# Local attention on one core: TensorE's order of scores, transposes and values, unit by unit or pair by pair

### Which function is being tuned?

```python
s_band = jnp.einsum('bqhgd,bkhd->bhgqk', qi, kb).astype(jnp.float32) * scale
s_band = jnp.where(mask, s_band, NEG_INF)
s_ctx = jnp.einsum('bqhgd,bkhd->bhgqk', qi, k_c).astype(jnp.float32) * scale
return sink_attend([s_ctx, s_band], [v_c, vb], sink_l)   # softmax with a sink column, times values
...
y_x = (o_x * jax.nn.silu(gate_x)) @ w_out
```

### Which lines change?

TensorE's loop goes in steps of two units. What was written in place becomes three functions: `score(u)`, `turn(u)` (the transposes) and `attend(w)` (the values of pair w). In an even step the scores of units `step` and `step + 1` go together, then the transposes of units `step - 3` and `step - 2`, then the values of pair `step // 2 - 2`. Every wait, bank and instruction is the same; the lists of the other engines are not touched. Against the order before, the scores of unit `step + 1` and the transposes of unit `step - 3` change places, in the 14 steps from 4 to 30.

```diff
-            for step in range(U + LAG + 1):
+            for step in range(0, U + LAG + 1, 2):
                 if step == 2:
                     for n in gates.following(3):
                         gates.matmuls(pe, 3, n)
-                if step < U:
-                    u = step
...
-                if step == LAG:
+                for u in (step, step + 1):
+                    if u < U:
+                        score(u)
+                if step == 2:
                     values_open(pe)
...
+                for u in (step - LAG, step + 1 - LAG):
+                    if 0 <= u < U:
+                        turn(u)
+                if step >= 4:
+                    attend(step // 2 - 2)
```

The waits inside `turn`, as they were:

```diff
+            def turn(u):
+                s = units[u][1]
+                for q in range(NX):
+                    pe.wait_ge(normed.sem, normed.at(at(u, q)))
+                    if u >= 1:
+                        pe.wait_ge(copied.sem, copied.at(at(u - 1, q)))
+                    for kt in keys(s):
+                        last = nc.tensor.transpose(ps[4 + q][:, kt * P:(kt + 1) * P],
...
+                    last.then_inc(turned.sem, turned.one())
```

More of the change, by code:

```diff
@@ L1499, in _, with score, attend @@
         def _(pe):
+            def score(u):
+                h, s = units[u]
+                first = keys(s)[0] * P
+                if u >= 2:
+                    pe.wait_ge(maxed.sem, maxed.at(u - 1))
+                for q in range(NX):
+                    lhsT, rhs = score_of(h, s, q)
+                    nc.tensor.matmul(scores(u, q)[:, first:KEYS], lhsT, rhs[:, first:KEYS], start=True, stop=True) \
+                        .then_inc(scored.sem, scored.one())
+            def turn(u):
+                s = units[u][1]
+                for q in range(NX):
+                    pe.wait_ge(normed.sem, normed.at(at(u, q)))
[3 more added lines that the diff above has]
+                        last = nc.tensor.transpose(ps[4 + q][:, kt * P:(kt + 1) * P],
+                                                   probs[:, u % BUFS, q, kt * P:(kt + 1) * P], m.ident[:, :])
+                    last.then_inc(turned.sem, turned.one())
+            def attend(w):
+                u = 2 * w + 1
+                pe.wait_ge(copied.sem, copied.at(at(u, NX - 1)))
+                if w >= 2:
+                    pe.wait_ge(taken.sem, taken.at(w - 1))
+                for kt in keys(units[u][1]):
+                    for i in range(2):
+                        u_i = 2 * w + i
+                        h, s = units[u_i]
+                        last = nc.tensor.matmul(ps[6 + w % 2][64 * i:64 * (i + 1), 0:N], v_of(h, kt),
+                                                probsT[:, u_i % 4, kt, :], start=kt == keys(s)[0], stop=kt == NT - 1)
+                last.then_inc(outed.sem, outed.one())
             scores_open(pe)
-            for step in range(U + LAG + 1):
+            for step in range(0, U + LAG + 1, 2):
                 if step == 2:
@@ L1515, in _ @@
-                if step == LAG:
-                    values_open(pe)
[L1517 to L1540, removed]
+                for u in (step, step + 1):
+                    if u < U:
+                        score(u)
```

### What does the profiler show before the change?

The page is one execution under the profiler, slowest core; times in us unless marked ns, Lnnn a source line. Parts: engine busy times, 40 slices in busy tenths (PEclk is TensorE's granted clock), DMA queues, the critical chain, the costliest instruction groups (busy, mean ns, idle before and its releaser), DMA issues.

```text
span 1829.7 us, 18873 instructions
## 1 busy us (share of the span) xinstructions
PE 1785.3 (98%) x7085; PEld 1005.5 (55%) x7085; DVE 923.4 (50%) x2175; ACT 433.0 (24%) x1041; POOL 81.0 (4%) x94
## 2 busy tenths in 40 slices
PE   6999999999999999999999999999999999999997
PEld 2675564458555644583446745788754344344432
DVE  4876678876888665769974143353441001000001
ACT  2221342102863222212123232122021111111111
POOL 0000001000001000006410000000010000000000
PEclk9999999999999999999999999999999999999999
DMA  9545103361104243410222511443659999999993
GB/s 402 211 174 205 69 24 138 104 252 60 79 1 175 99 160 122 177 69 24 75 85 100 184 46 40 173 184 138 246 231 406 427 427 428 428 428 428 428 428 157
DMA packets 31401, 367.61 MB, mean 201 GB/s; under 512 B 3675, under 2 KB 3788, under 8 KB 6348
## 3 DMA queue, kind: packets, MB, share of 16 engines
q1 hardware_dynamic: 31308, 366.36, 50.2%
HBM read 365.26 MB, written 1.09 MB: 200 GB/s over the span
## 4 chain that ended last, share of the span: by engine, by line
PE 61%; DVE 5%; issue 1%; ACT 0%; POOL 0%; DVEq 0%; POOLq 0%; ACTq 0%
PE bank L3694 12%; PE bank L2459 8%; PE bank L3731 6%; PE bank L1115 5%; PE bank L3715 3%; PE bank L3669 3%; PE bank L1233 3%; PE bank L2994 2%; PE bank L1869 2%; PE bank L1691 2%; PE bank L3500 2%; PE bank L1381 1%; PE bank L2748 1%; PE bank L1403 1%; PE bank L3320 1%
## 5 line engine op out<-in xcount | busy, mean ns | idle before, releaser
L426 DVE SCALAR_TENSOR_TENSOR product<-slot,cond_rows 128x1024 f32<-128x1024 f32 x160 | 199.2, 1245 | 19.0 <-DMA slot<-panels_dram 13.2
L2459 PE MATMUL bank<-hT,slot 128*128 128x512 f32 (+1 forms) x448 | 168.9, 531 | 0.0
L3771 DVE SCALAR_TENSOR_TENSOR hT<-hT,bank 128x512 f32<-128x512 f32 x16 | 11.0, 687 | 259.8 <-ACT hT L3806 259.8
L2459 PEld LDWEIGHTS bank<-hT,slot 128*128 128x128 f32 x448 | 83.4, 190 | 70.5 <-issue 67.4
L1115 PE MATMUL bank<-hT,slot 128*128 128x256 f32 x448 | 100.6, 379 | 0.4 <-DVE open_o L1138 0.4
L3731 PE MATMUL bank<-slot,hT 128*64 128x512 f32 x256 | 92.1, 596 | 0.0
L3694 PE MATMUL bank<-slot,scratch 128*64 128x512 f32 x256 | 90.6, 592 | 0.0
L1115 PEld LDWEIGHTS bank<-hT,slot 128*128 128x128 f32 x448 | 84.2, 190 | 11.7 <-DVE open_o L1138 0.8
L2241 PE MATMUL bank<-slot,hT 128*128 128x512 f32 x192 | 82.7, 592 | 0.0
L3731 PE MATMUL bank<-late_slots,hT 128*64 128x512 f32 x208 | 70.8, 595 | 1.0 <-ACT hT L3810 1.0
L3694 PE MATMUL bank<-late_slots,scratch 128*64 128x512 f32 x208 | 69.9, 592 | 0.0
(11 more groups left out here) (508 smaller groups left out, 3211.5 us busy)
## 6 DMA issues: line engine op xcount, KB each, us to landing
slot<-panels_dram SPq DMA_DIRECT2D x91, 2048.0 KB, 9.8
late_slots<-panels_dram SPq DMA_DIRECT2D x40, 2048.0 KB, 20.2
slot<-panels_dram SPq DMA_DIRECT2D x40, 1024.0 KB, 5.2
branch_slot<-panels_dram SPq DMA_DIRECT2D x9, 2048.0 KB, 23.0
mod_slot<-panels_dram SPq DMA_DIRECT2D x4, 2048.0 KB, 15.6
slot<-panels_dram SPq DMA_DIRECT2D x4, 1536.0 KB, 6.4
gate_rows_all<-gate_rows_dram SPq DMA_DIRECT2D x4, 1024.0 KB, 4.6
slot<-panels_dram SPq DMA_DIRECT2D x2, 1280.0 KB, 19.1
```

What stands on the lines that cost most here:

```text
L426: last = m.nc.vector.scalar_tensor_tensor(out=m.product[:], in0=m.slot(panel)[:, c * D:(c + 1) * D], scalar=1.0, in1=m.cond_rows[:, s, :], ...
L2459: last = nc.tensor.matmul(bank(g)[:, tokens], m.slot(i)[:, k * 512 + g % 4 * P:k * 512 + (g % 4 + 1) * P], m.hT[:, k, tokens], start=k == ...
```

### What were the times without the change?

| | |
|---|---|
| median of three runs | 1831.67 us (1830.61 to 1832.22) |
| the profiled execution | 1831.45 us, its span 1829.7 us |
| TensorE matmul busy | 1785.3 us (98%) |
| VectorE busy | 923.4 us (50%) |
| ScalarE busy | 433.0 us (24%) |
| GpSimd busy | 81.0 us (4%) |
| HBM | 200 GB/s over the span |

### Did it help?

About level: a run takes 0.17% more time than it did.

The changed kernel took 1835.01 us, the median of 22 runs (1832.46 to 1836.36), against 1831.51 us (22 runs, 1829.04 to 1832.41) of the kernel before, run beside it. The ratio is 1.0017, with a 95% interval from 1.0011 to 1.0024: slower by 2.0 to 4.4 us of 1831.5. The forecast was 1836.1 us in a range from 1832.9 to 1838.5.

A forecast was written before the change was run, and what follows sets the result against it. TensorE was taken to bound the kernel; net of 0.35 us saved per step, bank waits cost six steps 0.46, seven 0.23 and the first 0, so 4.4 us more: 1836.1 us, range 1832.9 to 1838.5.

The forecast's parts named there:

- What bounds: In a 9.50 us period of four units TensorE is busy throughout and bounds; VectorE 8.50, ScalarE 8.25.
- Changes of kind, 0.35 us a step: TensorE switching between scores, transposes, values: pairing saves 0.20 on scores, 0.15 on transposes per step, 4.9 us over 14 steps.
- The bank, T8 then T4: Large unit's transposes (T8), then small's (T4): T4 waits for ScalarE's copy, values (A) 2.26 after T8, net loss 0.46.
- The bank, T4 then T8: Small unit's transposes (T4), then large's (T8): T8 waits for ScalarE's copy, values (A) 2.03 after T4, net loss 0.23.
- The first step at nothing: First swapped step (units 1 and 2) costs 0: ScalarE's copies there already start late, behind exponentials.
- The end as it is: Function's end already has large then small transposes in a row, 2.35 us to the values; forecast to stay so.
- ScalarE and S at nothing: ScalarE's exponentials cost nothing, being 0.5 us ahead; scores (S) waiting for VectorE to read earlier scores also cost nothing.
- The sum: Whole kernel: six steps at 0.46, seven at 0.23, the first at 0, giving 4.4 us more, 1836.1 us.
- The first (only the changes of kind): Second transposes of each step never wait for the bank; the 4.9 us saved stay, 1826.8 us; chance 6%.
- The second (half of the loss is taken up): TensorE idle time behind the stretch, or shorter starts after waits, leaves about 2 us: 1833.7 us; chance 11%.
- The third (ScalarE late): Exponentials slip ahead of the copy TensorE needs; seven small-then-large steps lose up to 0.72 each, 1841.1 us; chance 8%.

The follow-up runs named there:

- the own bank: The changed order with small units' transposes in a bank of their own and a pair's values sharing one, against the kernel before: 1830.39 us against 1831.42, ratio 0.999.
- the half alone: New order only in the seven steps with small scores, old order elsewhere, against the kernel before: ratio 1.0007, stretch 77.96 us.

### Why was the prediction right, point by point?

**What bounds.** Right: TensorE alone. The other engines grew no longer, and a longer period only gave them idle time.

**Changes of kind, 0.35 us a step.** The size was right, and shown apart: with the own bank, T4 to A takes 1.46 against the 1.45 that I put together from the earlier trace rows, and scores in pairs take 1.92 us to the next start (483.41 to 485.33) against 2 x 1.06 separately. But the prediction's sentence that every change from one kind of instruction to another costs something goes too far. Ahead of the stretch, in the trace of the changed kernel, transposes stand between products of another part of the layer:

```profile
440.59 0.60 PE L2258 MATMUL bank<-cst,k 128*128 128x128 f32 x4
441.02 1.89 PE L1233 MATMUL bank<-fourth_tokens,slot 128*128 128x256 f32 x8
442.75 1.89 PE L1233 MATMUL bank<-hT,fourth_weights 128*128 128x256 f32 x8
```

Four transposes take 0.43 to the next start here, no more than four more in a row, where T4 in the earlier trace rows takes 0.58; and the eight products behind them take 1.73, the same as the eight behind their own kind (to the next start at 444.48). Both have 128*128 as the part of the array that they use (the figures with the star), while scores, transposes and values have 64*128, 128*128 and 128*64. What cost 0.15 to 0.20 us in these rows goes with a change of that part. This agrees with the Trainium skill, page "TensorEngine Tiling (Array Packing)", section Tiling Modes, which says that changing the tiling mode drains the engine. That the time is a drain, no run here shows. By that rule alone the whole would have been 4.9 us faster; it was slower, since the order that saves these changes opens a wait.

**The bank, T8 then T4.** Right: the halves at 1.44 and 1.92 were measured at 1.43 and 1.92, A at 2.26, and the net loss at 0.45 instead of 0.46.

**The bank, T4 then T8.** The mechanism was right, the size a little off: A came 1.99 after T4, not 2.03, so a step loses 0.18, not 0.23. The term of the sum was seven steps at 0.23, 1.6 us; it measured 1.28, the 1.43 of the half alone less the 0.15 at the function's end. I had taken 1.04 us for a T8 that starts on a wait from the earlier trace rows, and T8 here takes 0.99 (481.40 to 482.39).

**The first step at nothing.** Right: from the first transposes to the first values is 5.36 us in both kernels (461.23 to 466.59, the first of these from the trace of before, and 461.96 to 467.32).

**The end as it is.** Off by 0.15 us: T8 to A at the end grew from 2.35 to 2.50; the second transposes waited there for the normalised rows, 0.58 us. It grew where the last small scores were paired, and not with the large ones alone.

**ScalarE and S at nothing.** Right in the period; at the end ScalarE's exponentials came late, as above. In the period ScalarE came 0.55 us ahead of the copy of T4 (the 0.5 that I laid out) and 1.57 ahead of that of T8. No row of scores in the period carries a wait.

**The sum.** 4.4 us was forecast, 4.16 measured in the stretch: 6 x 0.45 + 7 x 0.18 + 0.15 = 4.1. That the two lie so close is in part luck: T4 then T8 was 0.3 us too high, and the end, put at nothing, took back 0.15. In whole runs it is 3.5 us by the medians, with an interval from 2.0 to 4.4. So the forecast's time lies at the upper end of what was measured, inside its range; the 0.2% that I set for "slower" was just missed by the ratio (0.17%), though the interval leaves no change out.

**Rivals.** The first (only the changes of kind) fell: the waits are in the trace, and without them the gain appears. The second (half of the loss is taken up) did not come as meant: from line 807 on, the changed kernel's profile and the second one of the kernel before take the same 1290.9 us, so no later wait gives the loss back; single executions differ by the clock. The third (ScalarE late) did not come in the period; at the end, late exponentials went with the 0.15 us above.

### What carries over to other kernels?

Before instructions of one kind are put together, look at what stood between them: it may be the cover for another engine's copy out of a bank that both use. Price the two sides from rows: what a change costs against the copy's full length plus the time until the next instruction starts. Where the copy can't be covered by the old neighbour, another buffer or another piece of work in the gap (here the values, one step later) keeps the gain.

### What did the runs show that was not expected?

The granted clock fell to half for 3.4 or 6.8 us near the experts' start in some executions and not in others; in the two compared above, TensorE had idled 1.71 us in the rows ahead of it, in both. With the 6.8 us drop, line 807 to the end took 1293.9 us in the kernel before; without any there, 1290.9 in the changed one; and with a drop of 3.4 us, 1290.9 or 1292.7 by where it fell. A difference of 3 us between two single profiles of this kernel therefore says nothing by itself, while the stretch of the function came out the same to 0.01 us in both executions of the kernel before.
